# A chunked recurrence whose old state is added by VectorE instead of through identity products on TensorE

**Profiler page.** One profiled execution on the slowest core, in us unless ns is written; L12 is line 12 of the kernel. 1 busy time (PEld: TensorE's weight loads), 2 busy tenths in 40 slices (PEclk: granted clock), 3 DMA queues, 4 the chain that ended last, 5 costly groups with the idle time before them and its releaser, 6 DMA issues. The chain is left out here.

```text
span 2952.3 us, 64289 instructions
## 1 busy us (share of the span) xinstructions
PE 2773.8 (94%) x27455; PEld 2304.0 (78%) x27455; DVE 1854.4 (63%) x3021; ACT 1425.0 (48%) x2235; POOL 466.4 (16%) x461
## 2 busy tenths in 40 slices
PE   6999899999889899999999999999989989999999
PEld 4994777777778677787669999999965856688877
DVE  5652566655565358765668888888875256466652
ACT  2213565566554242221357777777745346343331
POOL 1114444565551110000010000000010010000000
PEclk8999999999999999999999999999999999999999
DMA  5563000000000287755259999999952311222232
GB/s 216 178 235 121 25 22 22 22 22 22 3 3 4 96 289 272 283 201 193 91 200 420 366 371 364 370 366 372 364 201 86 114 39 39 83 86 99 90 116 68
DMA packets 76151, 482.19 MB, mean 163 GB/s; under 512 B 11363, under 2 KB 13283, under 8 KB 36496
## 3 DMA queue, kind: packets, MB, share of 16 engines
q1 hardware_dynamic: 59360, 418.48, 37.4%
q0 software_dynamic: 14256, 51.91, 5.0%
q10 hardware_dynamic: 2304, 8.39, 0.7%
HBM read 457.20 MB, written 34.13 MB: 166 GB/s over the span
## 5 line engine op out<-in xcount | busy, mean ns | idle before, releaser
L2510 DVE TENSOR_TENSOR sb_moe_w_lo<-w_ring,sb_moe_w_hi 128x1408 fp32r<-128x1408 f32 (+1 forms) x132 | 255.2, 1934 | 70.4 <-ACT sb_moe_w_hi L2455 68.8
L2358 PE MATMUL ps<-sb_moe_w_hi,sb_x_feat_lo 128*128 128x352 f32 x832 | 273.6, 329 | 5.2 <-DVE sb_moe_w_lo L2510 5.0
L2360 PE MATMUL ps<-sb_moe_w_hi,sb_x_feat_hi 128*128 128x352 f32 x832 | 267.7, 322 | 0.0
L2359 PE MATMUL ps<-sb_moe_w_lo,sb_x_feat_hi 128*128 128x352 f32 x832 | 267.0, 321 | 0.0
L2455 ACT ACTIVATE sb_moe_w_hi<-w_ring 128x2816 fp32r<-128x2816 f32 x80 | 204.3, 2553 | 2.9 <-DMA w_ring<-w_moe_up 2.1
L2358 PE MATMUL ps<-sb_moe_w_hi,sb_hid_feat_lo 128*128 128x256 f32 x572 | 163.3, 285 | 3.9 <-DVE sb_hid_feat_lo L2641 3.9
L2358 PEld LDWEIGHTS ps<-sb_moe_w_hi,sb_x_feat_lo 128*128 128x128 f32 x832 | 156.2, 188 | 11.8 <-issue 11.2
L2360 PE MATMUL ps<-sb_moe_w_hi,sb_hid_feat_hi 128*128 128x256 f32 x572 | 161.9, 283 | 0.0
L2359 PE MATMUL ps<-sb_moe_w_lo,sb_hid_feat_hi 128*128 128x256 f32 x572 | 161.9, 283 | 0.0
L1486 PE MATMUL ps<-sb_tb,w_ring 64*64 64x64 f32 x3840 | 141.5, 220 | 16.8 <-ACT sb_tb L1653 15.6
L2359 PEld LDWEIGHTS ps<-sb_moe_w_lo,sb_x_feat_hi 128*128 128x128 f32 x832 | 157.0, 189 | 0.0
(11 more groups left out here) (583 smaller groups left out, 7539.7 us busy)
## 6 DMA issues: line engine op xcount, KB each, us to landing
w_ring<-w_moe_up SPq DMA_DIRECT2D x67, 1408.0 KB, 8.4
sb_hm<-w_ada SPq DMA_DIRECT2D x48, 1024.0 KB, 6.9
w_ring<-w_ffn SPq DMA_DIRECT2D x22, 1024.0 KB, 4.9
w_ring<-w_up SPq DMA_DIRECT2D x22, 1024.0 KB, 4.8
sb_b_again<-w_moe_up SPq DMA_DIRECT2D x13, 1408.0 KB, 8.6
sb_hm<-w_moe_up SPq DMA_DIRECT2D x13, 1408.0 KB, 8.4
sb_t_again<-w_moe_up SPq DMA_DIRECT2D x13, 1408.0 KB, 8.0
w_ring<-w_moe_down SPq DMA_DIRECT2D x13, 1408.0 KB, 7.9
```

The lines of the kernel that those rows point to most:

```text
L2358: pe.matmul(out, x_lo, w_hi, start=first, stop=False)
L2359: pe.matmul(out, x_hi, w_lo, start=False, stop=False)
L2360: return pe.matmul(out, x_hi, w_hi, start=False, stop=end)
L2510: return V.tensor_tensor(WL[:, s, w], raw[raw_at(c, i)[0]][:, w], WH[:, s, w].bitcast(F32), ALU.subtract)
```

**Timings so far.**

- median of three runs: 2954.05 us (2951.44 to 2957.47)
- the profiled execution: 2954.69 us, span 2952.3 us
- TensorE (PE) busy: 2773.8 us, 94%
- VectorE (DVE) busy: 1854.4 us, 63%
- ScalarE (ACT) busy: 1425.0 us, 48%
- first and last multiplication of the state (VectorE): at 324.2 and 960.0 us
- 800 to 900 us: PE, DVE, ACT busy: 92.14, 60.57, 57.09 us
- 800 to 900 us: granted clock of TensorE: 1.00
- 700 to 800 us: PE, DVE, ACT busy: 90.18, 57.37, 60.58 us

**Reference program.**

```python
def step(s, inp):
    r_t, w_t, kk_t, a_t, k_t, v_t = inp
    s_kk = jnp.einsum('bhvk,bhk->bhv', s, kk_t)
    s = (s * w_t[:, :, None, :] - s_kk[..., None] * (kk_t * a_t)[:, :, None, :]
         + v_t[..., None] * k_t[:, :, None, :])
    return s, jnp.einsum('bhvk,bhk->bhv', s, r_t)
```

**Patch.** On TensorE the identity products that added the old state to the new one's sum in PSUM are left out. VectorE adds the old state (SBUF) to that sum (PSUM) into the other state buffer, waits for its own result by a semaphore, and multiplies it in place by the end factors. For n = 0, where there is no old state, only the multiplication is done.

```diff
+        z_sum = self.marks("chain_state_sum", [f"sum{x[1:]}" for x in links if x[0] == "Z" and x != "Z0"])
...
                                     pe.matmul(ps[hh, 5, to:to + CH], tr[d][hh, 0, :], VT[hh, u, chunk_at(n, d) // CH, :], start=True, stop=False)
-                                if n:
-                                    for hh in heads:
-                                        pe.matmul(ps[hh, 5, to:to + CH], ident[hh, hh], Zb[hh, n % 2, d, :], start=False, stop=False)
                                 for hh in heads:
                                     last = pe.matmul(ps[hh, 5, to:to + CH], tr[d][hh, 1, :], Us[hh, d, :], start=False, stop=True)
...
-                            V.tensor_tensor(Zb[:, (n + 1) % 2, :, :], ps[:, 5, 3 * P:4 * P].rearrange("p (d n) -> p d n", d=2),
-                                            AP(end.tensor, end.offset, [end.ap[0], (step, 2), (0, CH)]),
-                                            ALU.mult).then_inc(*dve_c.did(f"z{n}"))
+                            ends = AP(end.tensor, end.offset, [end.ap[0], (step, 2), (0, CH)])
+                            new, to = ps[:, 5, 3 * P:4 * P].rearrange("p (d n) -> p d n", d=2), Zb[:, (n + 1) % 2, :, :]
+                            if n:
+                                V.tensor_tensor(to, new, Zb[:, n % 2, :, :], ALU.add).then_inc(*z_sum.did(f"sum{n}"))
+                                dve.wait_ge(z_sum.sem, z_sum.at(f"sum{n}", p))
+                                new = to
+                            V.tensor_tensor(to, new, ends, ALU.mult).then_inc(*dve_c.did(f"z{n}"))
```

**Predicted.** The prediction took the order of work on TensorE to bound the stage, with short waits for late chain results. Saving 18.8 - 1 - 5 - 2 gave about 11 us, so 2943 us, range 2934 to 2957 us.

**Outcome.** New time over old: 1.0122, so slower.

The changed kernel takes 2987.32 us (median of four runs, 2985.63 to 2995.03) against 2955.48 us for the kernel before in the same comparison. The medians differ by 31.8 us, or 1.1%; the ratio of the comparison is 1.0122 with a 95% interval of 1.0101 to 1.0144. So the kernel is slower by some 32 us, where 11 us faster was forecast.

A forecast was written before the change was run, and what follows sets the result against it.

The forecast's parts named there:

- Added: 80 additions on VectorE of the multiplication's shape, 0.29 us each: VectorE's state chain: each addition plus a wait for its own result puts the ready state 0.35 us later.
- 0.06 us for the wait: VectorE's wait for its own sum before the multiplication, put at 0.06 us of the 0.35 us added.
- W still doesn't wait, by a narrow margin: TensorE's W in the usual step: the change takes 0.35 us of 0.43 us of slack behind four X steps.
- The strongest way to the other side: In-order VectorE delays X results, transposes and W by 0.35 us in most steps: 2963 us; slower by over 0.2%: chance 0.14.
- The forecast's own 6 us: Added waits of W: about 1 us together in stretches without filler, 5 us taken for the other steps (4 to 6).
- 18.8 us, the most that the change can bring: TensorE time saved by leaving out 320 identity products: 0.235 us a step over 80 steps.
- 2 us for waits for ScalarE's copies: TensorE waits that the identity products used to cover, eating 2 us or so of the saving.

**Why the prediction was wrong.**

In this part the state is the 128 x 128 buffer `Zb` (in the profile `sb_Z`), W is TensorE's product of a chain step that has to wait for the new state, U the product behind W, and X and T are the groups of 32 matmul instructions that TensorE works off between chain steps. The identity products are the ones that the change leaves out, and the stage is the stretch from the first to the last multiplication of the state by the end factors (from 324 to 960 us before).

**The main cause.** The forecast was 11 us faster and the kernel became 32 us slower, because the multiplication by the end factors now reads both of its inputs from SBUF, and such a VectorE instruction is held until the GpSimd instruction that is running ends. 18 of 80 multiplications were held, up to 3.41 us instead of 0.29 us, 30.6 us together. With nothing changed but the sum written back to PSUM, so that the multiplication reads one input there, no instruction was held and the kernel took 2951.4 us instead of 2987.3 us. With the identity products kept and two VectorE instructions in each step, moving the value between the two from PSUM to SBUF cost about the same again: 3001.0 us instead of 2963.7 us. And with GpSimd's multiplications of 3.44 us issued as two halves each, the changed kernel's longest multiplication fell from 3.41 to 1.83 us and its time to 2974.0 us. The Trainium skill, GPSIMD Engine Reference, section 8, "Key points", states that GpSimd shares its SBUF interfaces with VectorE, with contention for VectorE instructions in a two-port performance mode or with two SBUF inputs. By that rule this multiplication would contend and the addition, with one input in PSUM, would not; the trace agrees, with 2.91 us for the multiplication and 0.29 us for the addition beside the same GpSimd instruction.

**The step that failed: "Added: 80 additions on VectorE of the multiplication's shape, 0.29 us each".** The addition was sized rightly (0.291 us), but the multiplication was taken to stay as it was. Its shape stayed; its inputs moved from PSUM and SBUF to SBUF and SBUF. The prediction added 0.35 us to the chain, of which 0.06 us for the wait had no row behind it. In the median this was nearly right (sum and multiplication start 0.32 us apart); in one step of four or five it was wrong by 0.8 to 3.1 us. The trace of before held a warning that was not used. The timeline of the kernel before, VectorE's scans (line 1687, two inputs in SBUF) beside GpSimd:

```profile
727.22 0.67 DVE L1687 TENSOR_TENSOR_SCAN sb_cs<-sb_scan_steps,sb_sg 128x256 f32<-128x256 f32 x1
...
727.98 1.82 POOL L1247 TENSOR_TENSOR sb_ex_and_FR<-sb_cs,sb_sg 128x768 f32<-128x768 f32 x1 [10.98 <-DVE sb_cs L1687]
...
728.41 1.93 DVE L1687 TENSOR_TENSOR_SCAN sb_cs<-sb_scan_steps,sb_sg 128x256 f32<-128x256 f32 x1
```

The same scan takes 0.67 us with GpSimd idle and 1.93 us when GpSimd started just before it. Of the 48 scans the eight that began in that way took 1.93 to 2.23 us, and the 40 others at most 0.692 us. An instruction with one input in PSUM shows nothing of the kind: of the 88 old multiplications 39 began with at least 0.3 us of a GpSimd instruction still to run, and none took over 0.294 us.

**"W still doesn't wait, by a narrow margin".** The prediction read 0.43 us between the ready state and the start of W, of which the change would take 0.35 us. That was about right where nothing is held: with the value in PSUM and the products left out W waited 15.3 us in all, against 8.1 us before. In the changed kernel it waited 42.4 us, because a hold of up to 3.1 us can't be hidden by a filler of about 1.1 us (32 matmul instructions of X or T).

**"The strongest way to the other side: VectorE works in order, and the 0.35 us of each addition delays the X results and transposes", 2963 us.** This rival charged each step the full 0.35 us. The direction was right and the mechanism was not. The added instruction and wait alone, with the identity products kept and both instructions reading PSUM, cost 8.4 us in all, not 28 us. The forecast's own 6 us for the same (1 for unfilled steps, 5 for the others) was 2.4 us too low.

**"18.8 us, the most that the change can bring".** This is 80 steps of 0.235 us of TensorE. As an upper bound it held: leaving the products out brought 12.4 us with the value in PSUM and 13.6 us with it in SBUF. The forecast had taken off 2 us for waits for ScalarE's copies, which leaves 16.8 us, 4.4 us more than was measured in PSUM. Together with the 2.4 us that the added instruction was priced too low, the forecast of 11 us would have been too high by 7 us even without the hold: the kernel with the sum in PSUM is 4 us faster than before, 2951.4 against 2955.3 us. That lies inside the forecast's range, but not at its centre. Part of the difference lies behind the stage: in that run's profile the stage was 7.8 us shorter than before (628.0 against 635.8 us) and the part ahead of it 2.0 us, but the part behind it was 6.5 us longer. The clock was low for 20.5 us from 942.5 us on, where the recurrence drains. The kernel with two VectorE instructions by way of PSUM and the identity products kept has such a stretch too, 23.9 us from 957.9 us on, so leaving out the products is not what it takes; why it comes was not settled.

**Full account of the stage.** The windows view gives TensorE's busy time in the stage before, after, and with the sum in PSUM (us, then busy us and count for PE, PEld, DVE, ACT and POOL, granted clock, DMA share, GB/s):

```profile
324.24:960.00 635.76, 577.85 (x14882) 503.10 (x14882) 375.26 (x1216) 372.11 (x1100) 315.07 (x284) 1.00 0.05 14
323.35:988.40 665.05, 576.77 (x14242) 499.21 (x14242) 428.17 (x1296) 377.64 (x1100) 312.45 (x284) 0.97 0.04 13
322.23:950.24 628.01, 563.72 (x14242) 487.50 (x14242) 395.07 (x1296) 372.59 (x1100) 314.58 (x284) 0.99 0.05 14
```

The stage took 29.3 us more than before: TensorE was idle for 30.4 us more and busy for 1.1 us less. The waits of W for the state grew by 34.3 us; some others became shorter, those for ScalarE's copies before the X products by 2.1 us and before U by 2.3 us. That the busy time hardly fell, although 640 matmul instructions were gone, is the clock: it was at 1.2 instead of 2.4 GHz for 37.5 us, each time within 3.9 us of the start of a held multiplication. 32 T products took 1.76 us in one such stretch and 1.10 us outside:

```profile
797.34 1.76 PE L1499 MATMUL ps<-sb_xs,sb_tb 64*64 64x64 f32 x32
```

Against the kernel with the sum in PSUM, which has the same 14242 matmul instructions and 7.8 us of low clock in the stage, the hold cost 37.0 us of the stage: 24.0 us of idle TensorE and 13.1 us of longer busy time. The latter is near an estimate from the two levels, half of the 29.8 us of additional low clock, 14.9 us. The other pair, with the identity products kept, shows that the waits alone are enough for a large loss: moving the value from PSUM to SBUF lengthened its stage by 32.8 us, 30.2 us of it idle TensorE, with the low clock growing only from 8.6 to 13.7 us. These are readings of one profile of each kernel. The spans of the profiles before and after differ by 33.0 us; the other 3.7 us lie outside the stage.

**What to carry to other kernels.**

When a change moves work to another engine, compare the place of every input before and after, not only shape and count: a VectorE instruction of 0.29 us with one input in PSUM became one of up to 3.4 us when both were in SBUF and GpSimd was busy. Look in the trace of before for instructions with two SBUF inputs whose duration varies, and for what GpSimd does then. Where such an instruction stands in a dependent chain, keep its intermediate value in PSUM; here that alone was worth 36 us of 2987.

**What the runs showed that was not expected.**

- A held multiplication ends at nearly the same distance behind GpSimd's instruction: 0.145 to 0.153 us in all 73 of the three kernels that have them. The next GpSimd instruction can already have started: in one case it began at 707.63 us, and the held multiplication ended at 707.81 us.
- GpSimd can be the one that takes longer. With the products kept and the value in SBUF, a GpSimd instruction and the multiplication began within 0.01 us of each other in six steps. In five of them the multiplication took its 0.29 us and GpSimd's instruction 3.59 to 3.60 us instead of 3.43 to 3.45 us; in the sixth GpSimd's took 3.42 us and the multiplication 3.56 us.
- Halving GpSimd's instructions shortened the longest hold from 3.41 to 1.83 us but raised the number of held multiplications from 18 to 28, so that the sum hardly fell (30.6 to 28.2 us); the kernel was still 13.3 us faster.
- Gaps in TensorE's otherwise dense work often went with a stretch at half the clock that began in the gap or within 1.4 us behind it, but not always: in the changed kernel 11 of 14 gaps of 2.4 to 4.0 us did, but with the products kept and the value in SBUF only 4 of 15 gaps of 2.2 to 4.0 us.
- Writing to PSUM costs VectorE next to nothing here: the sum written there took 0.300 us in the median, and 0.291 us when written to SBUF.
